# The absorbed queries and the sampled heads of a latent attention layer, issued in pieces between wider products

**Profiler page.** One profiled execution on the slowest core, in us unless ns is written; L12 is line 12 of the kernel. 1 busy time (PEld: TensorE's weight loads), 2 busy tenths in 40 slices (PEclk: granted clock), 3 DMA queues, 4 the chain that ended last, 5 costly groups with the idle time before them and its releaser, 6 DMA issues.

```text
span 991.7 us, 16247 instructions; the slowest of 8 cores (983.0 to 991.7 us)
## 1 busy us (share of the span) xinstructions
PE 949.8 (96%) x6290; PEld 827.1 (83%) x6290; DVE 637.3 (64%) x976; ACT 500.4 (50%) x848; POOL 135.4 (14%) x151
## 2 busy tenths in 40 slices
PE   3999999999999999999999999999998998999997
PEld 2899999999999999988755899999995666655665
DVE  5733344433334456473377788888897988778896
ACT  5422232112223322254466576556557777778776
POOL 6400000000000035633000500000247000000000
PEclk9999999999999999997799999999999999899999
DMA  7435223222232232416130686766667999959994
GB/s 245 129 104 131 85 86 107 86 86 86 92 101 85 87 107 69 128 57 195 23 128 1 218 293 232 242 207 228 221 195 222 339 325 343 332 175 296 338 323 182
DMA packets 50603, 171.83 MB, mean 173 GB/s; under 512 B 6128, under 2 KB 9072, under 8 KB 50528
## 3 DMA queue, kind: packets, MB, share of 16 engines
q1 hardware_dynamic: 49488, 167.75, 52.2%
q0 software_dynamic: 1040, 3.05, 1.2%
HBM read 168.10 MB, written 1.63 MB: 171 GB/s over the span
## 4 chain that ended last, share of the span: by engine, by line
PE 82%; DVE 7%; DMA 4%; issue 3%; ACT 2%; POOL 2%; ACTq 0%; POOLq 0%; DVEq 0%
PE ps L452 19%; PE ps L453 19%; PE ps L454 19%; PE ps L459 10%; PE ps L460 5%; DVE wsplit L432 4%; DMA raw_spare<-in_w 3%; PE ps L811 1%; POOL sq L567 1%; PE ps L1144 1%; PE ps L1158 1%; PE ps L1167 1%; ACT wsplit L420 1%; PE ps L1013 1%; PE ps L1147 1%
## 5 line engine op out<-in xcount | busy, mean ns | idle before, releaser
L432 DVE TENSOR_TENSOR wsplit<-raw,wsplit 128x1024 fp32r<-128x1024 f32 (+1 forms) x175 | 216.6, 1257 | 29.8 <-ACT wsplit L420 29.6
L452 PE MATMUL ps<-sp,wsplit 128*128 128x264 f32 x736 | 211.5, 287 | 18.1 <-DVE wsplit L432 15.2
L420 ACT ACTIVATE wsplit<-raw 128x1024 fp32r<-128x1024 f32 (+1 forms) x175 | 178.4, 1041 | 77.4 <-PE ps L454 75.6
L453 PE MATMUL ps<-sp,wsplit 128*128 128x264 f32 x736 | 209.5, 285 | 0.0
L454 PE MATMUL ps<-sp,wsplit 128*128 128x264 f32 x736 | 209.3, 284 | 0.0
L432 DVE TENSOR_TENSOR wsplit<-raw_spare,wsplit 128x1024 fp32r<-128x1024 f32 x128 | 156.8, 1255 | 17.5 <-ACT wsplit L420 17.1
L452 PEld LDWEIGHTS ps<-sp,wsplit 128*128 128x128 f32 x736 | 139.5, 190 | 20.6 <-issue 14.5
L459 PE MATMUL ps<-sp,wsplit 128*128 128x416 f32 x472 | 145.8, 373 | 3.1 <-DVE sp L537 2.0
L453 PEld LDWEIGHTS ps<-sp,wsplit 128*128 128x128 f32 x736 | 139.7, 190 | 0.1
L454 PEld LDWEIGHTS ps<-sp,wsplit 128*128 128x128 f32 x736 | 139.0, 189 | 0.0
L420 ACT ACTIVATE wsplit<-raw_spare 128x1024 fp32r<-128x1024 f32 x128 | 129.9, 1050 | 5.6 <-DMA raw_spare<-in_w 5.1
(11 more groups left out here) (257 smaller groups left out, 1514.7 us busy)
## 6 DMA issues: line engine op xcount, KB each, us to landing
raw<-in_w SPq DMA_DIRECT2D x180, 512.0 KB, 4.9
raw_spare<-in_w SPq DMA_DIRECT2D x128, 512.0 KB, 8.8
x<-in_x SPq DMA_DIRECT2D x4, 528.0 KB, 10.7
l_park<-tab SPq DMA_DIRECT2D x1, 1024.0 KB, 12.7
kx<-krf POOLq DMA_DIRECT2D x2, 512.0 KB, 5.7
raw<-in_w SPq DMA_DIRECT2D x3, 256.0 KB, 3.3
w_bias<-l_park SPq DMA_DIRECT2D x16, 48.0 KB, 3.9
c_latT<-in_c_latT POOLq DMA_DIRECT2D x1, 512.0 KB, 4.1
```

The lines of the kernel that those rows point to most:

```text
L420: nc.scalar.activation(hi, raw_, ACT.Copy).then_inc(w_hi, 1)
L432: nc.vector.tensor_tensor(lo, raw_, hi.bitcast(F32), ALU.subtract).then_inc(w_lo, 1)
L452: nc.tensor.matmul(out, w[0], xx[1], start=first, stop=False)
L453: nc.tensor.matmul(out, w[1], xx[0], start=False, stop=False)
```

**Old kernel.**

| | before |
|---|---|
| time, median of 3 runs | 994.51 us |
| the profiled execution's own time | 993.54 us |
| its span, slowest core (cores 983.0 to 991.7) | 991.7 us |
| PE busy | 949.8 us (96%) |
| PEld busy | 827.1 us (83%) |
| DVE busy | 637.3 us (64%) |
| ACT busy | 500.4 us (50%) |
| share of the chain that ended last: PE / DVE / DMA | 82% / 7% / 4% |

**Computes.**

```python
cq = rms_norm(h @ w_dq, q_norm)
q = (cq @ w_uq).reshape(b_, s_, 16, 64 + 32)
q_nope, q_rope = q[..., :64], q[..., 64:]
...
q_lat = jnp.einsum('bshn,chn->bshc', q_nope, w_uk)      # absorbed queries
...
s = (einsum('bqhc,bkc->bhqk', ql, c_kv) + einsum('bqhr,bkr->bhqk', qr, k_rope)) * scale
p = softmax(where(mask, s, NEG_INF))
o_lat = einsum('bhqk,bkc->bqhc', p, c_kv)
...
o = jnp.einsum('bshc,chv->bshv', o_lat, w_uv)           # sampled heads
return o @ w_o, lat, k_rope
```

**Modification.** The absorbed queries of pair p are issued after query unit p + 6, so that pairs 0 to 5 stand between the units and only pairs 6 and 7 are left behind them. The sampled heads are issued in three parts (pairs 0 to 2, 3 to 5, 6 and 7) before, between and after the prompt scores of tasks 0 and 1. Their evictions on ACT and DVE move behind the first exponential and the first two maxima. The ring of three banks begins at bank 6 in place of 5. Each product keeps its operands.

```diff
-... for n in ("ukT", "ukA", "ukB", "uvs", "ukC")}: (5, 6, 7)
+... for n in ("ukT", "ukA", "ukB", "uvs", "ukC")}: (6, 7, 5)
...
             last.then_inc(mm_done, 1)
-
-        pe.wait_ge(q_upper, BEFORE[GROUP["ukT"]] - GROUP["uq"] - 3)
-        out = pe_bank(pe, GROUP["ukT"]).rearrange("p (c n) -> p c n", c=2)
-        for p in range(8):
-            pe.wait_ge(evicted, OUT[GROUP["uq"] + 4 + p + 1])
-            pe.wait_ge(q_upper, p + 1)
-            for ct in range(2):
-                last = nc.tensor.matmul(out[:, ct, lot(p, 2 * SQ)], pe_whole(pe, "ukT", 2 * p + ct), pairs_of(qs, p), start=True, stop=True)
-        last.then_inc(mm_done, 1)
+            if u >= 6:
+                pe_absorbed(pe, u - 6)
+        for p in (6, 7):
+            pe_absorbed(pe, p)
+
+    def pe_absorbed(pe, p):
+
+        pe.wait_ge(evicted, OUT[GROUP["uq"] + 4 + p + 1])
+        pe.wait_ge(q_upper, p + 1)
+        out = (pe_bank(pe, GROUP["ukT"]) if p == 0 else bank(GROUP["ukT"])).rearrange("p (c n) -> p c n", c=2)
+        for ct in range(2):
+            last = nc.tensor.matmul(out[:, ct, lot(p, 2 * SQ)], pe_whole(pe, "ukT", 2 * p + ct), pairs_of(qs, p), start=True, stop=True)
+        if p == 7:
+            last.then_inc(mm_done, 1)
...
+    def pe_sampled_heads(pe, pairs):
+
         pe.wait_ge(s_olat, 2)
-        out = pe_bank(pe, GROUP["uvs"])
         pe.wait_ge(k_spread, 4)
-        for p in range(8):
+        out = pe_bank(pe, GROUP["uvs"]) if 0 in pairs else bank(GROUP["uvs"])
+        for p in pairs:
             for k in range(2):
                 last = nc.tensor.matmul(out[:, lot(p, 2 * SQ)], pe_whole(pe, "uvs", 2 * p + k), ol[:, k, lot(p, 2 * SQ)], start=k == 0, stop=k == 1)
-        last.then_inc(mm_done, 1)
+        if 7 in pairs:
+            last.then_inc(mm_done, 1)
...
+        pe_sampled_heads(pe, range(0, 3))
         scores(0)
+        pe_sampled_heads(pe, range(3, 6))
         scores(1)
+        pe_sampled_heads(pe, range(6, 8))
         pe_keys(pe, 6)
...
         exps(0)
+        act_sampled_heads(act)
         keys_up(6)
...
         maximum(0)
         maximum(1)
+        dve_sampled_heads(dve)
         keys_low(6)
```

More of the change, by code:

```diff
@@ L162, in ahead @@
     return range(min(before + AHEAD, PIECES), min(SEEN[name, u] + AHEAD, PIECES))
-RINGS = {n: tuple(range(6)) for n in ("lat", "dq", "kr", "uq", "uv")} | {n: (5, 6, 7) for n in ("ukT", "ukA", "ukB", "uvs", "ukC")} | {"kv": tuple(range(4)), "swaq": (0, 1), "swao": (2, 3)}
+RINGS = {n: tuple(range(6)) for n in ("lat", "dq", "kr", "uq", "uv")} | {n: (6, 7, 5) for n in ("ukT", "ukA", "ukB", "uvs", "ukC")} | {"kv": tuple(range(4)), "swaq": (0, 1), "swao": (2, 3)}
 BANK, BEFORE = [], []
@@ L1079, in act_sampled, with act_sampled_heads @@
         pieces_hi(act, "uvs", 0)
+        return keys_up
+    def act_sampled_heads(act):
         act.wait_ge(mm_done, END["uvs"])
@@ L1082, in act_sampled @@
             nc.scalar.activation(o_hi[lot(e, VD), :, BAND:WT], sampled_out(e), ACT.Copy).then_inc(uv_hid, 1)
-        return keys_up
     def dve_sampled(dve):
@@ L1103, in dve_sampled, with dve_sampled_heads @@
         pieces_lo(dve, ahead("uvs", 0))
+        return keys_low
+    def dve_sampled_heads(dve):
         for e in range(2):
@@ L1107, in dve_sampled @@
         last.then_inc(evicted, 1)
-        return keys_low
     def pool_sampled(pool):
```

**Predicted.** TensorE was taken to bound the stretch, busy without a gap from 456 to 484 us. From 994.5 us, 5.5 for the clock fall and about 0.5 for hidden loads were subtracted, giving 988.5 us, range 984.5 to 994.5 us.

**Outcome.** Slower: a run takes 0.64% more time than it did.

The changed kernel takes 1000.34 us (median of 6 runs, 999.78 to 1003.27); the kernel before takes 994.8 us beside it. The ratio is 1.0064, with a 95% interval of 1.0036 to 1.0092: slower by 0.64%, where 988.5 us and a gain had been forecast.

The account below looks back on a forecast made before the run.

Parts of the forecast that it names:

- Moving them saves next to nothing by itself: perhaps 0.5 us: Two rows of narrow products, about 4 us each: moving them gains perhaps 0.5 us where a load hides under a wider product.
- two pairs, 8 passes or 1 us: Behind the query units: the last narrow products left in a row would be two pairs, 8 passes or 1 us.
- That the row of narrow products brings the clock down, and that the fall goes or gets short on most cores once it is spread: 456 to 484 us: core 4's fall costs about 10 us of full-speed work; spreading should remove or shorten falls on most cores.
- That one core, core 4, has the long fall, and that the 5.5 us to the next core can be won: Slowest core 4 ends 5.5 us after core 0 (986.2 us); without its long fall, 5.5 of about 10 us are collected.
- The way to the other side, "about 996 us": Query units thinned, clock low through the same 20 us on several cores, eviction waits 1 to 2 us; no separate chance given.
- Nothing counted for the earlier maxima: First maxima start some 2 us sooner, but the prompt's first turn also waits for unmoved key unit 6: counted as nothing.
- Wide scores between them: Sampled heads: parts of at most 12 passes with wide scores between, expected to help the clock; no separate size given.

**Why the prediction was wrong.**

The main cause of the outcome: the row of absorbed queries, 32 narrow passes in 3.7 us, was cover. Under it ACT and DVE split the weights of the first key unit. With five of the eight pairs moved between the query units, those units end 2.8 us later, the split starts 2.8 us later, and only three pairs, 1.42 us, are left for TensorE to do meanwhile. It waits 1.65 us before the first key unit on all eight cores, and 0.41 to 2.27 us more before the sampled scores. The waits are lost time themselves, and behind them, where the stretch is also thinned by narrow products, the granted clock fell to the 1.2 GHz level for 14 to 20 us on six of the eight cores of the trace. A mean clock of 0.986 or less was seen in 29 of 48 core executions of the changed kernel (60%), and in 47 of 192 of the kernel before (24%, in a longer series); beside that series, the changed kernel with its sampled heads back in a row had it in 32 of 64 and took 1.0055 of the kernel before. With the narrow products left where the change put them and the waits cut to 0.49 us and none, 3 of 72 had it, and the kernel took 992.13 us, 0.9968 of the kernel before, where the changed kernel stands at 1.0064.

- **"Moving them saves next to nothing by itself: perhaps 0.5 us", for the two rows of narrow products.** This step failed. The sum priced the row of absorbed queries by its own length and never asked what ran under it. The timeline before shows the split on ACT at 458.39 us and on DVE at 459.47 us, under a row from 457.77 to 461.4 us. From the end of the last query unit to split weights it takes 2.9 us (457.8 to 460.7 us). Behind the last unit the prediction counted two pairs, 8 passes or 1 us; the edit leaves three, 12 passes in 1.42 us, and even these cover only half of the 2.9 us. The term should have been a loss of 2 to 4 us on every core: 1.65 us plus 0.41 to 2.27 us.
- **That the row of narrow products brings the clock down, and that the fall goes or gets short on most cores once it is spread.** The forecast missed: six of eight cores had a long fall in place of one. The idea behind it held only without the waits. With the waits cut, the low clocks were 3 of 72 (47 of 192 in the kernel before on that chip); with the same reorderings and the products back in a row, 18 of 72 (20 of 112 on its chip). In the kernel as changed the waits outweighed it. On this the Trainium skill, "TensorE: Matmul & The Clock Gate", section "A second HAM failure mode: psum-queue depth-cycling", reads of another kernel, in bf16 with 512 columns: "the PE micro-idles between MM groups frequently enough that HAM oscillates" (HAM is its name for the block that gates the clock). The traces here agree that short waits can stand ahead of a fall: 1.65 us and 1.74 us on core 0 stand ahead of one of about 14 us.
- **That one core, core 4, has the long fall, and that the 5.5 us to the next core can be won.** This read one execution as if the fall belonged to one core. In 24 executions of the kernel before, at least one of the eight cores had a mean clock of 0.986 or less in 23, mostly one to three of them. In 17 of the 24 the slowest core was such a one, so the falls must go from nearly all cores before the time moves much. Even at 3 of 72 the gain was 0.3%, about 3 us.
- **The way to the other side, "about 996 us".** It named thinner query units, a clock that falls on several cores for some 20 us, and new waits for evictions between the units. Such falls came, but with the narrow products between the units and the waits behind them cut, none of eight cores fell there. A wait for an eviction exists, once, and is 0.26 us. The waits that cost stood behind the units and were not named. Leaving the six pairs 0 to 5 out altogether kept a wait of 1.44 to 1.75 us, and the low clocks were 17 of 72.
- **Nothing counted for the earlier maxima.** Right: with only the sampled heads put back in a row, the kernel still took 1.0055 of the kernel before, and with only the absorbed queries put back 0.9998. The sampled heads in parts neither cost nor gave anything that these runs can measure. Wide scores between them did not hold the clock up either: the short falls moved. In the trace of the kernel before, four of eight cores began to fall between 485 and 488 us, at the end of the row of sampled heads, and none from 497 to 509 us. With the heads in parts and the absorbed queries in a row, one fell at 489 us, and five fell at 499 to 503 us, behind a wait of 1.6 us of the prompt's softmax that every core of both kernels has.

How the loss adds up, on the chip of that longer series: with the absorbed queries spread and the heads in a row, the median span of the cores with a low clock was 996.2 us, against 992.3 us for the kernel before. That is 3.9 us, a little more than the three waits in its trace take on the mean of the eight cores (0.26 + 1.65 + 1.40 = 3.3 us). The mean span of the slowest core went from 993.7 to 999.1 us, 5.4 us; the remaining 1.5 us is put down, by argument and not by a run of its own, to the slowest core being picked from four fallen ones in place of two. A second way to divide the 5.4 us is an estimate from each slowest core's span times what its mean clock lacks to 1: that product went from 16.4 to 19.0 us, so that about 2.6 us are the clock and 2.8 us the waits. With the narrow products still spread and the waits cut, the same product, on the mean of all cores, fell from 11.5 to 8.7 us, while the rest of the span grew by 1.2 us, since 0.26 and 0.49 us of waiting were left.

Of the two waits the second, for the copy of the absorbed queries, seems to count for more. With that copy ahead of the late split and the 1.65 us wait left in, the ratio was 1.0015 on one chip and 0.9991 on another. But the first wait alone can have a long fall behind it: three of eight cores had one of 17 us on the first of these chips, none on the other. The changed kernel was not timed beside those runs, so the share of each wait stays open.

**What to carry to other kernels.**

Before moving products out of a row, look in the timeline at what the other engines do under that row: work that TensorE does while weights are split or results copied is cover, and it should be moved only with what it covers. If products are spread to hold the clock up, the same edit should start the next stage's weight split earlier, and put the copy that TensorE waits for ahead of work on transfers that may land late. Judge a clock effect on eight cores by how many core executions show it, not by the one core that had it in one trace.

**What was not expected of the hardware.**

- The clock fell with TensorE busy all the time: behind a row of 32 passes of 32 columns, with no wait, the granted clock went to 0.74 and 0.84 in the windows 460 to 464 and 464 to 468 us on one core of the kernel with that row put back and both waits taken out.
- A fall that began between 460 and 470 us lasted either 3.4 us or 14 to 20 us. In a long one the clock stayed down although TensorE was busy: in the changed kernel, core 7 was busy for all 4.00 us of each window from 468 to 484 us, and still at 0.50. Most of the work there was the sampled scores, in plain fp32 with 264 columns.
- Whether a core falls is a matter of the execution. The changed kernel had from 3 to 6 low clocks on its eight cores over six runs, while its first wait in the trace was 1.65 us on each core, and two of the cores had no fall behind it.
- Some cores ran at a granted clock of 0.81 from about 760 to 910 us on one chip, and none did in the profiles taken on two others; on one of those two some executions had cores with the same mean clock of about 0.96. The Trainium skill, "TensorE: Matmul & The Clock Gate", section "Seeing it yourself", speaks of a peak-current limit at 13/16 of the clock when three cores of a die run dense matmuls. 13/16 is 0.8125, and the trace agrees with that level. By that section of the Trainium skill the limit takes the whole die; here it held on cores 2 and 3 alone, while the other two cores of their die were at 1.00 from 760 to 780 us. What set it off, no run here shows.
